# Conv layers of a streaming encoder: layer norm sums with v stationary, one convolution block moved, v in whole rows, x's transfers moved

**Profiler page.** One profiled execution on the slowest core, in us unless ns is written; L12 is line 12 of the kernel. 1 busy time (PEld: TensorE's weight loads), 2 busy tenths in 40 slices (PEclk: granted clock), 3 DMA queues, 4 the chain that ended last, 5 costly groups with the idle time before them and its releaser, 6 DMA issues.

```text
span 2020.9 us, 35134 instructions; the slowest of 8 cores (1996.3 to 2020.9 us)
## 1 busy us (share of the span) xinstructions
PE 1928.0 (95%) x12176; PEld 1073.6 (53%) x12176; DVE 897.4 (44%) x1415; ACT 815.1 (40%) x1377; POOL 656.0 (32%) x490
## 2 busy tenths in 40 slices
PE   4998999998999999899999999999989999999997
PEld 1565445566445556444556644555654455664453
DVE  2332824542742643282352274264238135228335
ACT  4224632412645522463342364553245324236333
POOL 4562140166110069214016511006921401651100
PEclk9999999999999999899999999999999999999999
DMA  9677343458742348933235574224894324553412
GB/s 211 114 157 127 88 69 48 76 128 159 203 92 41 50 85 209 248 79 59 48 61 102 116 224 72 43 48 66 229 244 95 55 48 63 106 127 93 63 27 115
DMA packets 197465, 216.70 MB, mean 107 GB/s; under 512 B 130640, under 2 KB 142032, under 8 KB 193968
## 3 DMA queue, kind: packets, MB, share of 16 engines
q0 software_dynamic: 51888, 116.32, 30.9%
q1 hardware_dynamic: 95488, 81.19, 15.6%
q10 hardware_dynamic: 49920, 16.94, 3.4%
HBM read 238.31 MB, written 37.98 MB: 137 GB/s over the span
## 4 chain that ended last, share of the span: by engine, by line
PE 82%; DVE 6%; DMA 6%; issue 3%; ACT 2%; SPq 2%; DVEq 0%; POOL 0%; ACTq 0%; POOLq 0%
PE ps L404 21%; PE ps L523 19%; PE ps L465 17%; PE ps L479 11%; PE ps L423 6%; PE ps L392 3%; DMA rb<-lnd 2%; PE ps L502 2%; DVE tmp L873 2%; SPq L1132 2%; PE ps L440 1%; PE ps L442 1%; DMA creg<-creg 1%; DVE x L909 1%; DVE vreg L881 1%
## 5 line engine op out<-in xcount | busy, mean ns | idle before, releaser
L1010 POOL TENSOR_TENSOR cw<-band,prm_sb 128x2560 bf16<-128x2560 f32 x96 | 450.9, 4720 | 212.7 <-PE ps L423 98.2
L1001 POOL DMA_DIRECT2D wr<-w x308 | 165.6, 544 | 1051.5 <-PE ps L465 416.9
L465 PE MATMUL ps<-slot,wr 128*128 128x512 bf16 (+4 forms) x2304 | 477.3, 358 | 13.2 <-ACT slot L653 13.2
L404 PE MATMUL ps<-slot,wr 128*128 128x512 bf16 (+3 forms) x2304 | 472.3, 361 | 10.8 <-DVE slot L799 7.3
L404 PEld LDWEIGHTS ps<-slot,wr 128*128 128x128 bf16 x2304 | 224.6, 98 | 233.0 <-issue 25.1
L465 PEld LDWEIGHTS ps<-slot,wr 128*128 128x128 bf16 x2304 | 215.0, 98 | 208.2 <-issue 19.2
L890 DVE SCALAR_TENSOR_TENSOR slot<-ps,bs,slot 128x512 bf16<-128x512 f32 (+2 forms) x144 | 99.9, 694 | 353.6 <-ACT slot L653 320.9
L523 PE MATMUL ps<-vreg,wr 128*128 128x512 bf16 (+3 forms) x1152 | 235.4, 364 | 14.9 <-DVE x L909 13.1
L653 ACT ACTIVATE slot<-ps 128x512 bf16<-128x512 f32 (+4 forms) x288 | 156.5, 549 | 202.0 <-PE ps L465 201.2
L479 PE MATMUL ps<-wr,slot 128*128 128x512 bf16 x1056 | 229.9, 379 | 0.0
L826 DVE SCALAR_TENSOR_TENSOR creg<-tmp,ps 128x512 bf16<-128x512 f32 (+3 forms) x126 | 80.1, 636 | 332.1 <-ACT tmp L622 313.2
(11 more groups left out here) (63 smaller groups left out, 1348.1 us busy)
## 6 DMA issues: line engine op xcount, KB each, us to landing
wr<-w POOLq DMA_DIRECT2D x308, 256.0 KB, 5.6
creg<-creg SPq DMA_DIRECT2D x336, 45.0 KB, 3.0
wr<-wps POOLq DMA_DIRECT2D x48, 256.0 KB, 6.2
vd<-creg ACTq DMA_DIRECT2D x32, 352.0 KB, 3.8
vreg<-vd SPq DMA_DIRECT2D x32, 352.0 KB, 4.1
x<-x POOLq DMA_DIRECT2D x8, 1024.0 KB, 11.5
band<-band SPq DMA_DIRECT2D x48, 160.0 KB, 4.4
rb<-lnd SPq DMA_DIRECT2D x12, 512.0 KB, 10.3
```

Source lines behind the costliest of these rows:

```text
L404: mm = q.matmul(out=o[:, 0:wab(g, c)], lhsT=wr[:, w, k * 128:k * 128 + 128], rhs=hn(g, c)[:, k, lo(g, c):], start=(k == 0), stop=(k == NQ ...
L465: mm = q.matmul(out=o[:, 0:wzo(g, c)], lhsT=wr[:, w, k * 128:k * 128 + 128], rhs=hn(g, c)[:, k, zo(g, c):], start=(k == 0), stop=(k == NQ ...
L1001: q.dma_start(out=wr[:, n % NS, :], in_=piece).then_inc(d_w[n % NS], 16)
L1010: q.tensor_tensor(out=cw[2 * (e % 2) + h].rearrange("r g (c i) -> r g c i", i=P), in0=half_band.rearrange("r (g i) -> r g i", i=P).unsquee ...
```

**Old kernel.**

| | before |
|---|---|
| median time | 2021.07 us (three runs, 2016.79 to 2309.9) |
| profiled execution: its time / span of the slowest core | 2022.56 us / 2020.9 us |
| spans of the 8 cores | 1996.3 to 2020.9 us |
| granted TensorE clock, mean of a core | 0.985 to 0.992 of full |
| PE / PEld busy | 1928.0 us (95%) / 1073.6 us (53%) |
| DVE / ACT / POOL busy | 897.4 / 815.1 / 656.0 us |
| matmuls | 12176 |

**Task.**

```python
def conformer_conv_branch(h, w_in, dw, dw_b, ln_g, ln_b, w_out):
    a, b, z = jnp.split(jnp.einsum('bsd,de->bse', h, w_in), 3, axis=-1)
    u = a * jax.nn.sigmoid(b)
    u = lax.conv_general_dilated(u, dw[:, None, :], (1,), [(30, 0)], ...) + dw_b   # depthwise, causal, 31 taps
    u = layernorm(u, ln_g, ln_b)                  # mean and variance over the 1024 channels, each token
    u = jax.nn.silu(u) * jax.nn.silu(z)
    return jnp.einsum('bse,ed->bsd', u, w_out)

for i in range(4):
    h = h + mixer_i(rmsnorm(h, norm_g[i]))        # i even: conv, i odd: pool
return rmsnorm(h, final_g)
```

**Modification.**

`stat` swaps its operands: v and its squares become the stationary side, 88 of the 176 rows at a time, and eight columns of the constant matrix move. The sums lie in 88 partitions by 32 columns instead of 128 partitions by 352, and `ln_root` and `ln_var` work on 16 columns; the two rows of factors go to memory in one transfer, in token order, and `shift` reads the broadcast rows with a stride of eight. In `ln_rows`, v's last block is fetched behind the first chunk's broadcast instead of ahead of it. Block five's convolution, and its eviction, stand behind the second chunk of block seven's a and b projection instead of behind the third. v goes out and comes back in whole rows, also where the first rows are halo. The stores of the finished tile are issued earlier and the loads of x later, and at the start the first weights are issued after half of the first matrix is built.

```diff
+SH = S // 2
-        rst = part(rbreg, 2 * TT, S, 2)
-        s1 = sq[:, 0, 0:2 * S].bitcast(F32)
-        s2 = sq[:, 1, 0:2 * S].bitcast(F32)
+        rst = part(rbreg, 2 * TT, 2 * P, 2)[0:SH]
+        s1 = sq[0:SH, 0, 0:4 * P].bitcast(F32)
+        s2 = sq[0:SH, 1, 0:4 * P].bitcast(F32)
...
         def row2(g, i, c):
-            r = rb[c][:, i, :].rearrange("r (p s) -> r p s", p=P)[:, :, zo(g, c) // P:]
+            r = phases(rb[c][:, i, zo(g, c):])
...
                 for gr in range(8):
-                    first, end = e == 0 and gr == 0, e == NQ - 1 and gr == 7
-                    q.matmul(out=ps[7][:, a:S], lhsT=PM[:, 12, :], rhs=vph[e % 2][:, gr, a:], start=first, stop=end,
-                             skip_group_check=True)
-                    mm = q.matmul(out=ps[7][:, S + a:2 * S], lhsT=PM[:, 12, :], rhs=sqph[:, gr, a:], start=False,
-                                  stop=end, skip_group_check=True)
+                    end = e == NQ - 1 and gr == 7
+                    for i, terms in enumerate((vph[e % 2], sqph)):
+                        for b in range(2):
+                            mm = q.matmul(out=ps[7][0:SH, 16 * i + 8 * b:16 * i + 8 * b + 8],
+                                          lhsT=terms[:, gr, SH * b:SH * b + SH], rhs=PM[:, 12, 0:P],
+                                          start=(e == 0 and gr == 0 and i == 0 and b == 0), stop=end,
+                                          skip_group_check=True)
                 mm.then_inc(m_stat, 1)
...
                             if c == 1 and e >= 3:
                                 stat(g, e - 3)
+                            if (e, c) == (7, 1):
+                                conv(g, 5)
...
-                        conv(g, e - 2)
+                        if e < 7:
+                            conv(g, e - 2)
...
-            load_ab(0, 0)
             q.memset(ones[:], 1.0 / D)
...
-            build(0, 0)
+            build(0, 0, [0])
+            load_ab(0, 0)
+            build(0, 0, [1])
             load_ab(0, 1)
...
                             build(n, 0)
+                            store_x(q, t - 1, 0, 0)
                             build(n, 1)
                             load_ab(g, 6)
+                            store_x(q, t - 1, 0, 1)
...
-                            if L == 0:
-                                store_x(q, t - 1, e // 2 - 1, e % 2)
+                            if L == 0 and e < 6:
+                                store_x(q, t - 1, e // 2, e % 2)
                         for e in range(NQ):
                             load_o(g, e)
-                            if L == 0 and e < 6:
-                                load_x(q, t, e // 2, e % 2)
+                            if L == 0 and e in (3, 4, 5):
+                                load_x(q, t, (e - 3) // 2, (e - 3) % 2)
+                        if L == 0:
+                            for i in range(3, 6):
+                                load_x(q, t, i // 2, i % 2)
...
-                q.dma_start(out=v_ch[:, e, :, a:],
-                            in_=vd[e].rearrange("g (c p) s -> (g c) p s", p=P)[:, :, a:]).then_inc(d_v[e], 16)
+                q.dma_start(out=v_ch[:, e, :, :],
+                            in_=vd[e].rearrange("g (c p) s -> (g c) p s", p=P)).then_inc(d_v[e], 16)
...
-                off = [2 * P * S0[c] for c in range(3)]
-                for c in range(3):
-                    q.dma_start(out=lnd[off[c]:off[c] + 2 * N[c]].rearrange("(i p s) -> p i s", i=2, p=P),
-                                in_=rst[0:8, :, S0[c]:S0[c] + LEN[c]]).then_inc(d_lnw[c], 16)
-                v_in(g, 7)
+                q.dma_start(out=lnd.rearrange("(i b m p) -> m i b p", i=2, b=2, p=P),
+                            in_=rst.rearrange("m i (b p) -> m i b p", b=2)).then_inc(d_lnw, 16)
...
                 for c in range(3):
-                    q.wait_ge(d_lnw[c], 16 * (n + 1))
-                    q.dma_start(out=rb[c][:].rearrange("r i n -> r (i n)"),
-                                in_=lnd[off[c]:off[c] + 2 * N[c]].partition_broadcast(128)).then_inc(d_ln[c], 16)
+                    if c == 0:
+                        q.wait_ge(d_lnw, 16 * (n + 1))
+                    if c == 1:
+                        v_in(g, 7)
+                    rows = lnd.rearrange("(i n) -> i n", i=2)[:, P * S0[c]:P * S0[c] + N[c]]
+                    q.dma_start(out=rb[c], in_=rows.partition_broadcast(128)).then_inc(d_ln[c], 16)
```

More of the change, by code:

```diff
@@ L297, in build_program @@
         d_prm, d_pm, d_sc = map(sem, ("d_prm", "d_pm", "d_sc"))
-        d_lnw = [sem(f"d_lnw{c}") for c in range(3)]
+        d_lnw = sem("d_lnw")
         d_ln = [sem(f"d_ln{c}") for c in range(3)]
@@ L435, in stat @@
                     q.wait_ge(a_lg, rms_no(*last) + 1)
-                a = zs(g)
                 q.wait_ge(a_vsq, 8 * n + e + 1)
                 for gr in range(8):
-                    first, end = e == 0 and gr == 0, e == NQ - 1 and gr == 7
-                    q.matmul(out=ps[7][:, a:S], lhsT=PM[:, 12, :], rhs=vph[e % 2][:, gr, a:], start=first, stop=end,
-                             skip_group_check=True)
-                    mm = q.matmul(out=ps[7][:, S + a:2 * S], lhsT=PM[:, 12, :], rhs=sqph[:, gr, a:], start=False,
-                                  stop=end, skip_group_check=True)
+                    end = e == NQ - 1 and gr == 7
[5 more added lines that the diff above has]
+                                          skip_group_check=True)
                 mm.then_inc(m_stat, 1)
@@ L658, in square_v @@
                 q.wait_ge(m_stat, n)
-                a = zs(g)
-                q.activation(out=sqph[:, :, a:], in_=vph[e % 2][:, :, a:], func=AF.Square).then_inc(a_vsq, 1)
+                q.activation(out=sqph, in_=vph[e % 2], func=AF.Square).then_inc(a_vsq, 1)
             def v_out(g, e):
-                n, w, a = conv_no(g), e % 2, zs(g)
+                n, w = conv_no(g), e % 2
                 q.wait_ge(v_ph, 4 * (8 * n + e) + 4)
-                q.dma_start(out=vd[e].rearrange("g r s -> r g s")[:, :, a:],
-                            in_=vph[w][:, :, a:]).then_inc(d_vw[w], 16)
+                q.dma_start(out=vd[e].rearrange("g r s -> r g s"), in_=vph[w]).then_inc(d_vw[w], 16)
             def ln_root(g):
-                n, a = conv_no(g), zs(g)
+                n = conv_no(g)
                 q.wait_ge(m_stat, 8 * n + 8)
-                q.activation(out=s1[:, a:], in_=ps[7][:, a:S], func=AF.Square).then_inc(a_mu2, 1)
+                q.activation(out=s1, in_=ps[7][0:SH, 0:16], func=AF.Square).then_inc(a_mu2, 1)
                 q.wait_ge(v_var, n + 1)
-                q.activation(out=s1[:, a:], in_=s2[:, a:], func=AF.Ln, bias=zero1[:, 0:1], scale=1.0).then_inc(a_lnl, 1)
+                q.activation(out=s1, in_=s2, func=AF.Ln, bias=zero1[0:SH, 0:1], scale=1.0).then_inc(a_lnl, 1)
                 q.wait_ge(a_lnl, n + 1)
-                for c in range(3):
-                    q.wait_ge(d_lnw[c], 16 * n)
-                q.activation(out=rst[:, 0, a:], in_=s1[:, a:], func=AF.Exp, bias=zero1[:, 0:1],
+                q.wait_ge(d_lnw, 16 * n)
+                q.activation(out=rst[:, 0, :], in_=s1, func=AF.Exp, bias=zero1[0:SH, 0:1],
                              scale=-0.5).then_inc(a_lnr, 1)
@@ L854, in ln_var @@
             def ln_var(g):
-                n, a = conv_no(g), zs(g)
+                n = conv_no(g)
                 q.wait_ge(a_mu2, n + 1)
-                q.scalar_tensor_tensor(out=s2[:, a:], in0=ps[7][:, S + a:2 * S], scalar=LN_EPS, in1=s1[:, a:],
+                q.scalar_tensor_tensor(out=s2, in0=ps[7][0:SH, 16:32], scalar=LN_EPS, in1=s1,
                                        op0=ALU.add, op1=ALU.subtract).then_inc(v_var, 1)
                 q.wait_ge(a_lnr, n + 1)
-                q.scalar_tensor_tensor(out=rst[:, 1, a:], in0=ps[7][:, a:S], scalar=-1.0, in1=rst[:, 0, a:],
+                q.scalar_tensor_tensor(out=rst[:, 1, :], in0=ps[7][0:SH, 0:16], scalar=-1.0, in1=rst[:, 0, :],
                                        op0=ALU.mult, op1=ALU.mult).then_inc(v_nmr, 1)
@@ L947, in vector_program @@
                                     evict_fold(j, k, h)
-                        evict_v(g, e - 2)
+                            if (e, c) == (7, 1):
+                                evict_v(g, 5)
+                        if e < 7:
+                            evict_v(g, e - 2)
                     evict_v(g, 6)
@@ L1034, in gpsimd_program @@
                 q.memset(u_sb[i][:, :, HC:HC + SKIP_AB[0] // P], 0.0)
+                q.memset(vph[i][:, :, 0:zs(0)], 0.0)
             q.memset(rst, 0.0).then_inc(g_const, 1)
             q.wait_ge(d_prm, 16)
-            build(0, 0)
+            build(0, 0, [0])
+            load_ab(0, 0)
+            build(0, 0, [1])
             load_ab(0, 1)
```

**Outcome.** The edit cost 5.1% of the run time.

The change made the kernel slower: 2124.9 us (median; 2119.81 us the fastest) against 2020.47 us (median of four executions), a ratio of 1.0514 with a 95% interval of 1.0482 to 1.0546.

What follows compares the result with a forecast made beforehand. TensorE, busy 95% of the span, was taken to bound the kernel, so its queue time and waits count. Terms +6 - 9 + 2 gave about 1 us less: 2020 us, range 1993 to 2058.

Steps and rivals of the forecast that it cites:

- the layer norm's sums: Layer norm's sums on TensorE: 32 matmuls a block at 42 ns, 1.34 us against 1.21 us before; 6 us lost in all.
- z's waits: TensorE's waits around the late broadcast of the rows: earlier broadcast and moved x loads take back 9 of 13.2 us.
- block five: Convolution moved ahead of block seven's last projection: nothing back of 17.8 us waits for shuffled blocks, about 2 us more waiting.
- The rival in which narrow weight loads space matmuls by 75 ns: Sums with 88-column loads: 2.4 us a block, 57 us more, time 2071 us; slower by over 2% given 0.12.

**Why the prediction was wrong.**

**The main cause, a term that the sum did not hold.** The prediction was about 1 us less than before: 6 us lost in the layer norm's sums, 9 us taken back from z's waits, 2 us lost by block five. It had no term for `shift`, VectorE's two operations that apply the broadcast rows, although the change makes it read the broadcast rows with a step of eight words instead of contiguously. On VectorE that read took an operation of 128x1024 from 1.23 to 2.02 us, in 144 operations of various widths 100 us of busy time (897.4 to 997.9 us). With that line alone undone in the changed kernel the time was 2015.78 us instead of 2124.9; with that line alone put into the old kernel it was 2129.12 us instead of 2020.5. Both say the same 109 us. That is more than the measured loss of 104 us, since the rest of the change gave 5 us back, and the cause is shown.

**Why it reached the end.** The failing step was to reason that TensorE bounds the kernel because it is busy 95% of the span, so that what counts is its own queue and its waits, and then to price only waits that the trace of before already had. That a longer operation on VectorE, busy 44% of the span, could make new waits was not asked. Both shares are averages over the whole kernel. In the output projection VectorE was nearly level with TensorE: in the fourth convolution pass, the 43 us from 1187 to 1230 in the kernel before had VectorE busy for 37.9 us (the third busy time in this line; TensorE's is the first):

```profile
1187.00:1230.00 43.00, 42.06 (x213) 20.55 (x211) 37.92 (x56) 26.52 (x44) 7.07 (x14) 1.00 0.53 144
```

A unit of two shift operations and a gate took VectorE about 3.07 us back to back, and TensorE 3.5 us for the two z blocks of the unit; with the stride VectorE takes 4.66 us. From the end of the last convolution block to the next layer's first projection the fourth pass took 97.4 us in the changed kernel and 79.1 us with the line undone. Over all six passes, as the mean of the eight cores, this stretch took 572 us against 473 us with the line undone. These are 99 us, and the cores' mean spans lie 103 us apart, so nearly all of the loss arises there. Of TensorE's waits, 88 us stand for evictions in the z and output projections, against 8 us with the line undone. The granted clock also fell, from 0.990 with the line undone to 0.978 in the median core; by that ratio, an estimate, about 1% of the time.

**The stride itself.** It is the distance between neighbours that costs: read in steps of two words instead of eight, the operation took 1.22 us again and the whole kernel 2018.6 us, in one execution. The Trainium skill's page "SBUF — State Buffer" (note on SBUF cachelines) holds that consecutive accesses to one 16-byte line come at full rate, with two hits in a line needed for it, and that every access that crosses to a new line is paid for. The two steps agree with that: 8 bytes hit each line twice and took 1.22 us, 32 bytes hit it once and took 2.02 us. The Trainium skill's "Vector Engine (DVE) Microarchitecture Reference" (section on the SBUF access granule) wants runs of at least two adjacent words for the full rate. The step of two words has no such runs and took 1.22 us all the same, so here the trace does not agree. The same section gives 1.73 ns per column where one source hops 4 KiB at every element, against 1.054 ns contiguously; here, with a step of 32 bytes, it was 2.02 us for 1024 columns, 1.97 ns. An estimate by these two figures of the Trainium skill's microarchitecture reference, over the 132,352 columns of the 144 operations, is 90 us, where 100 were measured.

**The sums: right.** 42 ns between matmuls with 88 columns of weights and eight moving columns was assumed, 1.34 us a block; 41 ns and 1.32 us were measured, against 1.21 us before. Added up over the 48 blocks, as the mean of the eight cores, that is 64 us against 57, 7 us lost where 6 were forecast. No row stood for the 42 ns, which was picked between 30 and 75, so that it came this close is partly luck. The rival in which narrow weight loads space matmuls by 75 ns did not come; that the time still ended on that side has nothing to do with TensorE's weights.

**z's waits: right in kind, too small in size.** These are TensorE's waits for PSUM banks that the z projection needs and that ScalarE has not yet emptied. Of 13.2 us, 9 were to come back by the earlier broadcast and the x loads' new places. With contiguous reads no wait of the z projection was left in the list at all, 13 us. The gain is larger than that list: from the end of the last convolution block to the next layer, over six passes and as the mean of the eight cores, the kernel before took 495 us and the changed kernel with contiguous reads 473 us. Of these 22 us, 18 lie in the third and fifth convolution passes, the two in which x was loaded. How much of it the moved x loads bring and how much the reordered broadcast was not tried apart.

**Block five: the sign right, the size wrong.** The change convolves block five ahead of block seven's last projection instead of behind it, so that the transfer of block seven's u could start earlier. The forecast said that this u itself would now hold the transfer, and put about 2 us on it. The transfer does start 1.2 us later, held by that u. But putting the convolution back, with contiguous reads, took the time from 2015.78 to 1993.94 us, so the move costs 22 us. The waits for shuffled blocks were 28.9 us with it and 10.2 us without. Two microseconds for six passes were far too little. In the fourth pass the transfer's start alone is later by 1.2 us, and block seven's convolution began 2.7 us later, counted from the start of the two pieces of work that traded places, since the transfer also took longer from its first issue to that convolution (9.3 us, against 7.8 us with block five in its old place). The forecast left out what else the move sets free. With block five convolved earlier, GpSimd starts building the next matrices earlier (2.2 us after that point, against 4.8 us), and so issues the next weight load earlier (11.5 us, against 14.1 us), 0.1 us before the last of the transfer's eight pieces. In all six passes of the slowest core the weight load behind that building goes out 11.1 to 11.5 us after that point with the move, and 13.7 us or later without; the last piece took 3.8 to 8.1 us to land with it and 2.3 to 3.7 us without. That this meeting is what lengthens the transfer is read from the two traces side by side; no run moved those loads alone.

**All but the stride: about right by luck.** The rest of the change came to 5 us less than before, where 1 us less was forecast. That small sum hides two large terms: 22 us lost by block five, where 2 were forecast, and 27 us (2020.5 to 1993.94) gained by the rest, where 3 were (9 taken back, 6 lost in the sums). The two errors nearly cancel.

**What to carry to other kernels.**

When a change turns one side of a layout (here the sums, whose transposed form yields tokens in order), follow the new order to every reader and price each changed access pattern by bytes between neighbours, also on an engine that looks half idle. Ask in which stretch that engine is level with the busiest one: there its operations have no slack, and what they lose is multiplied by the passes. And when work is moved to release a transfer earlier, write down everything that the transfer waits for, since what is pushed behind may hold it longer, and everything else that the move releases earlier, since that may run beside the transfer.

**What the runs showed of the hardware.**

- VectorE's two-operand operation on 128x1024 elements in SBUF took 1.22 us when its fp32 rows operand was read contiguously, 1.22 us with a step of 8 bytes and 2.02 us with a step of 32 bytes; whether the other operand was bf16 or fp32 made no difference (2.018 and 2.019 us).
- The same step of eight words cost nothing that shows where PSUM was read: `make_u` (L829 after) reads its bank so, and took 0.69 us for 128x512. The contiguous shift took 1.219 us for 1024 columns and 0.952 us for 768, which leads to 0.69 us for 512.
- Matmuls with 88 weight columns and eight moving columns followed each other every 41 ns; a 16-column matmul with 128 weight columns left the next one 30 ns later.
- In the changed kernel TensorE stood idle for 3.03 us before block seven's convolution of the fourth pass, and the granted clock over that convolution was 0.64 of 2.4 GHz, so that part of it ran at the lower level of 1.2 GHz; its 40 matmuls took 4.7 us (1189.85 to 1194.54), against 3.0 us in the same pass with contiguous reads (1136.81 to 1139.85). The windows of the changed kernel: us, busy time of PE, PEld, DVE, ACT and POOL with their instructions, granted clock, DMA share and GB/s.

```profile
1180.00:1189.80 9.80, 6.77 (x74) 4.70 (x73) 2.23 (x5) 3.60 (x5) 5.33 (x3) 1.00 0.74 138
1189.80:1194.60 4.80, 4.75 (x42) 4.78 (x43) 1.57 (x3) 0.00 (x0) 0.00 (x0) 0.64 0.67 229
```
